# Output projection, second norm and feed-forward as one program, and modulation slabs loaded at once

## The edit

The modulation weights: five slabs get memory of their own, and all eight are asked for at the start; each product is written to four groups of 32 rows, whose sums are added by a product with a picking matrix that also turns them; the bias comes in with the other vectors. VectorE scales five blocks of hT, ScalarE three. Projection, norm and feed-forward become one program with a new order of the last products and turns; the part of 2 hidden blocks comes first. In the final norm tiles 0 to 5 are scaled by ScalarE and multiplied by the gain on GpSimd.

```diff
-ADA_FIRST = 8
+ADA_FIRST, ADA_OWN = 8, 5
...
+            for i in range(ADA_OWN):
+                sp.dma_start(own[:, i, :].rearrange("p (k n) -> p k n", k=KB),
+                             A["w_ada"][0, :, 256 * i:256 * i + 256].rearrange("(k p) n -> p k n", p=P)).then_inc(own_in[i], 16)
...
-            for k in range(4, KB):
+            for k in range(5, KB):
                 nc.scalar.activation(hT[:, k, 0:SEQ], hT[:, k, 0:SEQ], ACT.Identity, bias=K.modT[:, 0, k, 0:1],
...
+            def turn_mod(i):
+                pe.wait_ge(summed, i + 1)
+                pe.wait_ge(picked, 4)
+                for b in (2 * i, 2 * i + 1):
+                    mm = nc.tensor.matmul(ps[:, MODT, 9 * b:9 * b + 9], mod[:, P * b:P * b + P], pick[:], start=True, stop=True)
+                return mm
...
-                    mm = nc.tensor.matmul(ps[0:9, SUMS + i % 2, 0:256], cT[:, k, 0:9], slab_of(K, n)[:, k, :],
-                                          start=(k == 0), stop=(k == KB - 1))
+                    r = 32 * (k % 4)
+                    mm = nc.tensor.matmul(ps[r:r + 32, SUMS + i % 2, 0:256], cT[:, k, :], w[:, k, :],
+                                          start=(k < 4), stop=(k >= 4))
...
 def ffn_parts():
-    return [(f, min(FPART, FB - f)) for f in range(0, FB, FPART)]
+    short = FB % FPART
+    return [(0, short)] + [(f, FPART) for f in range(short, FB, FPART)]
...
-def project_out_and_norm(K, W, merged, x, hi, lo, source):
+def out_and_ffn(K, W, merged, x, hi, lo, hidden, source):
...
-    seq += [(2, 0), (0, SUM), (1, SUM), (2, 1), (2, 2), (3, 0), (3, 1), (3, 2), (2, 8), (3, 8)]
-    seq += [(s, t) for t in range(3, 7) for s in (2, 3)]
-    seq += [(2, SUM), (3, SUM), (2, 7), (3, 7)]
+    seq += [(2, 0), (0, SUM), (1, SUM), (2, 1), (2, 2), (2, TT), (3, 0), (2, 3), (3, 1), (3, TT), (2, 4), (3, 2), (2, SUM), (3, SUM),
+            (2, 5), (3, 3), (2, 6), (3, 4), (2, 7), (3, 5), (3, 6), (3, 7)]
...
+    tile_at = [0, 1, 2, TT, 3, 4, 5, 6, 7]
+    turn_behind = {(2, 4): 0, (3, 2): 1, (2, 5): 2, (2, 6): 3, (2, 7): 4, (3, 6): 5, (3, 7): 6}
...
+    norms = [0, 1, TT, 2, 3, 4, 5, 6, 7]
+    on_pool = [t < 6 for t in norms]
...
+            for i, t in enumerate(norms):
+                if on_pool[i]:
+                    pool.wait_ge(y_scaled, sum(on_pool[:i + 1]))
+                    nc.gpsimd.tensor_tensor(x[:, t, :], x[:, t, :], fg, ALU.mult).then_inc(pool_done, 1)
...
+                if on_pool[i]:
+                    act.wait_ge(inv, i + 1)
+                    nc.scalar.activation(x[:, t, :], x[:, t, :], ACT.Copy, scale=stat[:, 3, t:t + 1]).then_inc(y_scaled, 1)
...
+                        if i < 3:
+                            pe.wait_ge(part_done, (NO - 2, NO, NO)[i])
+                            pe.wait_ge(h_split, (3, 6, TT)[i])
+                        if i == 2:
+                            pe.wait_ge(act_half, TT)
+                            pe.wait_ge(dve_half, TT)
+                            pe.wait_ge(extra, 4)
...
+                            if i == 0:
+                                turn(7 + h)
...
-                dve.wait_ge(inv, i + 1)
-                v.scalar_tensor_tensor(x[0:r, t, :], x[0:r, t, :], stat[0:r, 3, t:t + 1], fg[0:r, :],
-                                       ALU.mult, ALU.mult).then_inc(done, 1)
+                if not on_pool[i]:
+                    dve.wait_ge(inv, i + 1)
+                    v.scalar_tensor_tensor(x[0:r, t, :], x[0:r, t, :], stat[0:r, 3, t:t + 1], fg[0:r, :],
+                                           ALU.mult, ALU.mult).then_inc(dve_done, 1)
```

More of the change, by code:

```diff
@@ L72, in add @@
         span[name][1] = len(slabs)
-    for i in range(ADA_FIRST):
+    for i in range(ADA_OWN, ADA_FIRST):
         add("ada", (k8(0), cols(A["w_ada"], 256 * i, 256)))
@@ L126, in first_norm @@
     first, last = K.span["ada"]
-    n_slabs = last - first
+    n_slabs = ADA_FIRST
     SUMS, VECS, MODT, TURNS = 0, 2, 3, 4
@@ L134, in first_norm @@
         cT = K.cT
-        mod = sb("mod", [9, 2 * D])
+        mod = sb("mod", [P, 2 * D])
+        pick = sb("mod_pick1", [P, 9])
+        own = sb("ada_slabs", [P, ADA_OWN, SLAB])
+        own_in = [K.sem(f"ada_slab_in{i}") for i in range(ADA_OWN)]
         vec_rows = sb("vec_rows", [P, 2, P])
@@ L140, in first_norm @@
         stat = sb("n1stat", [P, 4, 9])
-        c_in, vec_in, mod_b, x_in = K.sem("c_in"), K.sem("vec_in"), K.sem("mod_bias_in"), [K.store_sem(f"x_in{t}") for t in range(9)]
+        c_in, vec_in, picked, x_in = K.sem("c_in"), K.sem("vec_in"), K.sem("mod_pick1_step"), [K.store_sem(f"x_in{t}") for t in range(9)]
         silu_done, cT_ps, cT_done = K.sem("c_silu_done"), K.sem("cT_in_psum"), K.sem("cT_done")
@@ L240, in _ @@
             v.tensor_copy(cT[:, :, 0:9], ps[:, VECS, 0:72].rearrange("p (k s) -> p k s", k=KB)).then_inc(cT_done, 1)
+            v.tensor_copy(pick[:], K.ident[:, 0:9]).then_inc(picked, 1)
+            for q in range(1, 4):
+                dve.wait_ge(picked, q)
+                v.tensor_tensor(pick[:], pick[:], K.ident[:, 32 * q:32 * q + 9], ALU.add).then_inc(picked, 1)
             divide(0)
@@ L263, in _ @@
             dve.wait_ge(low_moved, TT)
-            for k in range(4):
+            dve.wait_ge(high_moved, TT)
+            for k in range(5):
                 v.tensor_scalar(hT[:, k, 0:SEQ], hT[:, k, 0:SEQ], K.modT[:, 1, k, 0:1], K.modT[:, 0, k, 0:1],
@@ L305, in _ @@
                     t += 1
-                n = first + i
-                pe.wait_ge(*ring_landed(K, n))
+                if i < ADA_OWN:
+                    pe.wait_ge(own_in[i], 16)
+                    w = own[:, i, :].rearrange("p (k n) -> p k n", k=KB)
+                else:
+                    n = first + i - ADA_OWN
+                    pe.wait_ge(*ring_landed(K, n))
+                    w = slab_of(K, n)
                 if i >= 2:
@@ L310, in _ @@
                 for k in range(KB):
-                    mm = nc.tensor.matmul(ps[0:9, SUMS + i % 2, 0:256], cT[:, k, 0:9], slab_of(K, n)[:, k, :],
-                                          start=(k == 0), stop=(k == KB - 1))
+                    r = 32 * (k % 4)
+                    mm = nc.tensor.matmul(ps[r:r + 32, SUMS + i % 2, 0:256], cT[:, k, :], w[:, k, :],
+                                          start=(k < 4), stop=(k >= 4))
                 mm.then_inc(prod, 1)
-            pe.wait_ge(vec_in, 80)
+                if i:
+                    turn_mod(i - 1)
+            pe.wait_ge(vec_in, 96)
             tr(ps[:, VECS, 0:120], vec_rows[0:120, 0, :], K.ident[0:120, 0:120])
[L316 to L322, removed]
+            tr(ps[:, VECS, 120:168], vec_rows[0:48, 1, :], K.ident[0:48, 0:48]).then_inc(vec_ps, 1)
+            turn_mod(n_slabs - 1).then_inc(modT_ps, 1)
 def project(K, hT, T):
@@ L2441, in _ @@
                     v.tensor_tensor(to, part[:, u % 2, :], to, ALU.add).then_inc(done, 1)
-def project_out_and_norm(K, W, merged, x, hi, lo, source):
+def out_and_ffn(K, W, merged, x, hi, lo, hidden, source):
     nc, A, ps = K.nc, K.A, K.ps
-    first = W.span["out"][0]
+    first, ffn_first = W.span["out"][0], W.span["ffn"][0]
     shift, scale = K.modT[:, 2, :, :], K.modT[:, 3, :, :]
     SUM = 9
-    seq = [(0, t) for t in range(9)] + [(1, 8)] + [(1, t) for t in range(8)]
-    seq += [(2, 0), (0, SUM), (1, SUM), (2, 1), (2, 2), (3, 0), (3, 1), (3, 2), (2, 8), (3, 8)]
-    seq += [(s, t) for t in range(3, 7) for s in (2, 3)]
-    seq += [(2, SUM), (3, SUM), (2, 7), (3, 7)]
+    seq = [(0, t) for t in range(9)] + [(1, TT)] + [(1, t) for t in range(TT)]
+    seq += [(2, 0), (0, SUM), (1, SUM), (2, 1), (2, 2), (2, TT), (3, 0), (2, 3), (3, 1), (3, TT), (2, 4), (3, 2), (2, SUM), (3, SUM),
+            (2, 5), (3, 3), (2, 6), (3, 4), (2, 7), (3, 5), (3, 6), (3, 7)]
+    NO = len(seq)
@@ L2454, in project_out_and_norm @@
     upto = {x: i + 1 for i, x in enumerate(seq)}
[L2455 to L2460, removed]
+    added_by = {x: sum(1 for s, t in seq[:i + 1] if t != TT) for i, x in enumerate(seq)}
@@ new lines, in out_and_ffn @@
+    tile_at = [0, 1, 2, TT, 3, 4, 5, 6, 7]
+    turned_by = [sum(1 if t == TT else 2 for t in tile_at[:i + 1]) for i in range(9)]
+    halves_by = [sum(1 for t in tile_at[:i + 1] if t < TT) for i in range(9)]
+    turn_behind = {(2, 4): 0, (3, 2): 1, (2, 5): 2, (2, 6): 3, (2, 7): 4, (3, 6): 5, (3, 7): 6}
+    divided_behind = {(2, 3): 0, (3, TT): 1, (2, SUM): 2, (2, 5): 3, (2, 6): 4, (2, 7): 5, (3, 6): 6, (3, 7): 7}
+    moved_behind = {(3, 2): 0, (2, 5): 1, (3, 3): 2, (3, 4): 3, (3, 5): 4, (3, 7): 5}
@@ L2461, in project_out_and_norm @@
+    parts = ffn_parts()
+    downs = [(0, t) for t in (0, 1, 2, 3, 4, TT, 5, 6, 7)] + [(1, TT)] + [(1, t) for t in range(TT)]
+    norms = [0, 1, TT, 2, 3, 4, 5, 6, 7]
+    on_pool = [t < 6 for t in norms]
+    a_hi, a_lo = hidden[:, 0:FPART, :], hidden[:, FPART:2 * FPART, :]
     with ExitStack() as ctx:
@@ L2464, in project_out_and_norm @@
         gate = sb("o_gate", [P, 2, D])
```

(198 more changed lines are left out.)

213 lines of the change are left out of this document (26 added, 187 removed).

## What the kernel has to compute

```python
def layer(x, c, pos, conv_state, ssm_state, attend, p):
    mod = (jax.nn.silu(c) @ p['w_ada'] + p['b_ada'])[:, None, :]
    sh1, sc1, g1, sh2, sc2, g2 = jnp.split(mod, 6, axis=-1)
    h = rmsnorm(x, p['norm1_g']) * (1 + sc1) + sh1
    ...
    merged = (jax.nn.sigmoid(gs) * (y_ssm @ p['w_proj_ssm'])
              + jax.nn.sigmoid(ga) * (y_attn @ p['w_proj_attn']))
    x = x + g1 * (merged @ p['w_out'])
    h2 = rmsnorm(x, p['norm2_g']) * (1 + sc2) + sh2
    gate, up = jnp.split(h2 @ p['w_ffn_in'], 2, axis=-1)
    x = x + g2 * ((jax.nn.silu(gate) * up) @ p['w_ffn_out'])
    return x, (k, v, ki, new_conv, new_ssm)
# y = rmsnorm(x, final_g); 1024 prompt tokens and 8 samples, width 1024, hidden 2816, all float32
```

## The kernel as it stood

| what | value |
|---|---|
| profiled execution, its span | 2903.71 us, 2902.0 us |
| TensorE busy over the span | 2731.9 us (94%) |
| 0 to 62 us: TensorE busy, DMA share | 43.27 us, 0.80 |
| DMA in full slices (share 0.99) of the first 64 us | about 310 to 410 GB/s |
| 2010 to 2118 us: TensorE busy, granted clock | 82.19 us, 0.90 |
| 2118 to 2849 us: TensorE | busy throughout in the stretches read |
| 2860 to 2902 us: TensorE, VectorE busy | 22.55 us, 32.80 us |
| 96 adds of down products to x (L2829): median, longest | 0.693 us, 3.739 us |

### One profiled run, no edit

The page is one execution under the profiler, slowest core; times in us unless marked ns, Lnnn a source line. Parts: engine busy times, 40 slices in busy tenths (PEclk is TensorE's granted clock), DMA queues, the critical chain, the costliest instruction groups (busy, mean ns, idle before and its releaser), DMA issues. The chain is left out here.

```text
span 2902.0 us, 40422 instructions
## 1 busy us (share of the span) xinstructions
PE 2731.9 (94%) x16247; PEld 2313.3 (80%) x16247; DVE 1517.7 (52%) x2754; ACT 678.5 (23%) x1430; POOL 804.5 (28%) x475
## 2 busy tenths in 40 slices
PE   7999999997999898999979989998789999999997
PEld 4888656665788578999956679998788989898985
DVE  3313399923555377667369953644724242424246
ACT  3121211114676121121157731101210000000001
POOL 0000440004320044434336543322332223322220
PEclk9999999997999689999989999999989999999998
DMA  7120234531000354333257554322121111112011
GB/s 225 33 73 22 67 108 144 161 101 33 23 16 9 87 161 151 125 124 125 81 148 201 153 171 139 109 81 96 30 73 44 44 44 44 44 44 59 30 44 59
DMA packets 296356, 256.07 MB, mean 88 GB/s; under 512 B 21376, under 2 KB 274680, under 8 KB 296075
## 3 DMA queue, kind: packets, MB, share of 16 engines
q1 hardware_dynamic: 263096, 188.66, 22.0%
q10 hardware_dynamic: 25936, 56.36, 5.3%
q0 software_dynamic: 7136, 8.46, 1.0%
HBM read 189.53 MB, written 64.02 MB: 87 GB/s over the span
## 5 line engine op out<-in xcount | busy, mean ns | idle before, releaser
L2259 PE MATMUL ps<-h_lo,w_hi 128*128 128x344 f32 x1472 | 471.3, 320 | 4.9 <-PEq L2461 4.9
L2261 PE MATMUL ps<-h_hi,w_lo 128*128 128x344 f32 x1472 | 470.1, 319 | 0.0
L2260 PE MATMUL ps<-h_hi,w_hi 128*128 128x344 f32 x1472 | 470.0, 319 | 0.0
L2238 POOL CAST w_hi<-ring 128x2048 fp32r<-128x2048 f32 (+1 forms) x50 | 97.1, 1943 | 767.4 <-PE ps L2261 702.9
L2259 PEld LDWEIGHTS ps<-h_lo,w_hi 128*128 128x128 f32 x1472 | 277.3, 188 | 5.6 <-issue 5.3
L2261 PEld LDWEIGHTS ps<-h_hi,w_lo 128*128 128x128 f32 x1472 | 277.1, 188 | 0.0
L2260 PEld LDWEIGHTS ps<-h_hi,w_hi 128*128 128x128 f32 x1472 | 276.7, 188 | 0.3
L2259 PE MATMUL ps<-s_h_lo,s_w_hi 128*128 128x344 f32 x792 | 258.2, 326 | 2.4 <-ACT z_block L1590 2.4
L2260 PE MATMUL ps<-s_h_hi,s_w_hi 128*128 128x344 f32 x792 | 253.0, 319 | 0.0
L2261 PE MATMUL ps<-s_h_hi,s_w_lo 128*128 128x344 f32 x792 | 252.9, 319 | 0.0
L477 PE MATMUL ps<-ring,hT 128*128 128x256 f32 (+3 forms) x1152 | 237.5, 368 | 5.9 <-PEq L129 5.9
(11 more groups left out here) (435 smaller groups left out, 5170.1 us busy)
## 6 DMA issues: line engine op xcount, KB each, us to landing
ring<-in_w_ada SPq DMA_DIRECT2D x24, 1024.0 KB, 7.5
ring<-in_w_in SPq DMA_DIRECT2D x23, 1024.0 KB, 5.7
ring<-in_w_ffn_in SPq DMA_DIRECT2D x44, 512.0 KB, 5.1
ring<-in_w_in SPq DMA_DIRECT2D x24, 512.0 KB, 8.4
s_post<-post ACTq DMA_DIRECT2D x24, 512.0 KB, 2.9
post_chunk<-s_post SPq DMA_DIRECT2D x32, 384.0 KB, 3.8
ring<-in_w_ffn_out SPq DMA_DIRECT2D x10, 1024.0 KB, 5.0
s_sig<-sig ACTq DMA_DIRECT2D x16, 516.0 KB, 6.8
```

Of the source, the lines that this page charges most:

```text
L2238: self.nc.gpsimd.tensor_copy(hi, raw).then_inc(self.hi_done, 1)
L2259: nc.tensor.matmul(out, ah, bl, start=(i == 0), stop=False)
L2260: nc.tensor.matmul(out, ah, bh, start=False, stop=False)
L2261: mm = nc.tensor.matmul(out, al, bh, start=False, stop=(i == len(terms) - 1))
```

## Measured

The edit saved 1.4% of the run time.

The kernel after takes 2865.18 us (median of 4 runs, 2861.93 to 2867.54) beside 2905.79 us before: a ratio of 0.9862, 95% interval 0.9846 to 0.9878, so about 40 us less. The profiled execution took 2863.35 us, its span is 2861.6 us.

What follows compares the result with a forecast made beforehand. The prediction took TensorE, 94% busy, to bound the kernel and its idle time as what can be won. Gains of 16 at the start, 17 plus 2 in the middle and 9 at the tail sum to 44 us: 2862 us, range 2844 to 2879.

Steps and rivals of the forecast that it cites:

- The bound: Whole kernel: TensorE bounds it at 94% busy, so its idle time at first norm, feed-forward step and tail can be won.
- The start: First norm to projection: grouped products unload TensorE, DMA lands at about 37 us, projection at about 45; 16 us gained.
- The middle: Output projection to feed-forward: of 25.8 us TensorE waits, 17 gained by early samples' turn, late last turns, no border.
- 2 more for the clock: Output projection to feed-forward: 2 us more gained from a TensorE clock that was 0.90 there.
- GpSimd's splits: Output projection to feed-forward: waits on these splits will leave some of the 25.8 us; 17 taken as gained.
- The tail: Kernel's end: long part last, TensorE about 2.9 us a tile, ScalarE about 3, against VectorE's 3.14; 9 us gained.
- The other side: Start, early turns and tail: strongest way to a slower kernel, about 2918 us; slower by over 0.2% given 0.02.
- starved token tiles: Kernel's start: token tiles starve behind eight slabs, so the start gains nothing; part of the slower case, about 2918 us.
- stalling early turns: Output projection to feed-forward: early turns stall TensorE as much as before; part of the slower case, about 2918 us.
- six blocked adds: Kernel's end: GpSimd blocks an add in each of six tail tiles for 2 us; part of the slower case.

## Review

### Why the prediction was right, and where its terms were off

The forecast was 2862 us, in a range of 2844 to 2879, and faster; the kernel takes 2865.18 us. The main cause of the 40 us is TensorE's idle time taken away at two places, with faster modulation products at a third. About 20 us come from the step from output projection to feed-forward, 16 of them from hiding the second norm's last tiles behind the first feed-forward products (with the border between the programs put back alone, the kernel was about 17 us slower, and the stage 16.2 us longer). About 11 us come from the start, and none of them is left without the modulation products in four row groups (with these alone undone the kernel was about 12 us slower, and the projection began at 61.95 us, exactly as before, in place of 50.83). Nearly 7 us come from waiting for token tiles one by one at the entry to the output projection (with one wait for all nine, about 7 us slower). Sum by stages: 11.1 + 6.8 + 20.4 + 2.4 - 0.3 = 40.4 us, as measured. That the prediction's sum, 44, came so close is luck in part: one missed term (6.8) and two that were too large (by 4.9 and 6.6) nearly cancel.

**The bound: right.** The prediction looked for TensorE's idle time at three places. Between the first projection product and the merge's last add, where nothing was forecast, nothing moved (1905.6 and 1905.9 us).

**The start, 16 us forecast: mechanism right, size too large (11.1).** The forecast said that grouped products take some 20 us off TensorE and that the DMA then ends the first norm at about 37 us. The products did shrink, from 3.62 to 1.07 us a slab where TensorE ran at its full clock. The Trainium skill, TensorEngine Tiling (Array Packing), section Overview, puts the gain of four tiles at up to 4 times; the trace agrees, with 3.4 times. The landing was the mis-sized step: the last slab was asked for at 26.9 us and took 13.6, so it landed at about 40.5 us and not at 37. In the four other profiles that leave this start as it is, TensorE waits 1.35 to 1.42 us for that slab and begins on it at 40.1 to 40.5 us; in the kernel after itself, at its lower clock, it comes to it at 40.65 without a wait. Of the 3.5 us, 1.1 are in the sum, which took eight slabs of 1024 KB for 8 MB where they are 8.4; the rest falls to the end of that landing, where the DMA share was 0.68 from 38 to 40 us and 0.13 in the next two. The steps from there to the projection, forecast at 8 us, took 10.2 (40.65 to 50.83); some 1.3 of that is TensorE's clock, which had fallen by then (below). Asking for all slabs at once is the smaller part: with the ring of three put back the projection began at 54.49 us, 7.5 of the 11.1 us still gained, and without the row groups the early requests gained nothing.

**The entry, not forecast: 6.8 us.** The change also gives each token tile of the output projection a semaphore of its own (`x_in` becomes a list of nine, in lines that the cut diff leaves out); the prediction passed over it. Before, VectorE sat 6.7 us until the last of nine tiles had landed, and TensorE stood for 5.2 us behind the split of the third tile, which VectorE does only after that wait. One wait for all nine, put back alone, brought the wait back at 6.9 us.

**The middle, 17 us forecast and 2 more for the clock: right, 20.4 measured.** The waits of 25.8 us fell to 8.1, which is 17.7, and TensorE's busy time in the stage fell by 2.6 us, with a granted clock of 0.97 in place of 0.89. What the prediction left for GpSimd's splits is there, 2.0 us ahead of the second hidden product. It did not say how the gain divides: about 16 us are the hidden last tiles, and 4 are left for the new order with the samples ahead, which was not tried by itself.

**The tail, 9 us forecast: wrong in size, 2.4 measured, which is no more than this stage varies by.** The step that failed is taking 9 us from TensorE's idle time. The prediction's own numbers (TensorE needs about 2.9 us a tile, ScalarE's chain of square, root and scale about 3, in place of 3.14) give 1 to 2 us over nine tiles, and no term says how the rest was to come out of that idle time. The cadence did come down, from 3.14 to 2.84 us, by ScalarE's chain. But GpSimd's product held one early add for 2.69 us in place of 0.69, and ScalarE, which now scales six tiles as well, is idle for less than half a microsecond a tile from 2843 us on and finishes later behind the last product: 12.5 us from there to the end in place of 9.9. TensorE makes its last product about 13 us ahead of the end, as before, and idles for 16.5 of the last 42 us, not far from the 19.5 of before. With the final norm on VectorE alone the stretch from its first square to the end took 34.5 us in place of 37.1, so the move to GpSimd and ScalarE cost about 2.5 us. The held add had two inputs in SBUF and overlapped GpSimd's product (2831.13 to 2833.54 us). That such adds wait for GpSimd is also in the Trainium skill, GPSIMD Engine Reference, section 1. Specifications (shared SBUF interfaces, contention with VectorE's instructions that have two SBUF inputs); the trace agrees, and the products with the gate, which read PSUM beside one SBUF input, don't wait: 0.67 to 0.69 us throughout. Each half of the tail's change, undone alone, left the whole time where it was within the noise (ratio 0.9866 with VectorE alone and 0.9868 with the short part last, beside 0.9862), and the kernel before, which has neither half, needs 775.2 us for the last stage against 772.8.

**The other side.** The strongest way to a slower kernel needed starved token tiles, stalling early turns and six blocked adds. The token tiles did not starve: the last of the eight full ones was turned at 30.2 us, before the change at 35.2. The samples' early turn no longer shows a wait, and in the tail one add was blocked by 2 us and two products with the gain by 0.5 to 0.6, not six adds.

### What to carry to other kernels

Look at the border between two programs stage by stage: a last tile's chain over three engines that ends in a wait of TensorE is hidden by giving TensorE products of the next stage that need only the earlier tiles, and that was worth more here than all work on the final norm. A wait on one semaphore for many loads is read from the profile as idle time "until DMA" of the last of them, and it went away here when each load got its own. Moving work off the engine that paced the tail gained nothing here, since the engines that took it had no slack to the end: follow the time from the first tile to the last store, not the cadence alone.

### What the runs showed that was not expected

TensorE's granted clock at the start fell to its lower level (0.50, which is 1.2 GHz of 2.4) with the grouped products, in the kernel after from 36 us on, although the engine is recorded as busy without a gap there. The stretch of 34 to 45 us, by the view of stretches (us, busy us and instructions of TensorE, its weight loads, VectorE, ScalarE, GpSimd; clock, DMA share, GB/s), of the kernel after and of the one with one-group products:

```profile
34.00:45.00 11.00, 11.00 (x86) 6.44 (x78) 2.04 (x6) 0.00 (x0) 0.00 (x0) 0.57 0.65 178
```
```profile
34.00:45.00 11.00, 11.00 (x61) 5.20 (x60) 2.46 (x6) 1.26 (x4) 0.00 (x0) 1.00 0.56 162
```

With one group the clock stayed at 1.00 from 18 to 52 us. With four the engine waits more: in the kernel after it stood 2.6 us for the second slab ahead of 21 us, ran at 0.50 from 22 to 28 us, at 1.00 from 30 to 34, and fell again with no wait over 0.3 us in between. In the four other profiles with the same start it stood about 1.4 us for the last slab. In three of them it ran that slab at the lower level, in the fourth still at the higher (the last slab's products, TensorE, with the border put back and then with the final norm on VectorE alone):

```profile
40.47 1.94 PE L335 MATMUL ps<-ring,cT 128*32 128x256 f32 x16 [1.42 <-DMA ring<-in_w_ada]
```
```profile
40.33 1.07 PE L335 MATMUL ps<-ring,cT 128*32 128x256 f32 x16 [1.38 <-DMA ring<-in_w_ada]
```

From there to the projection it took 10.2 us at the lower level, in the kernel after and in those three, and 8.9 in the fourth, where the projection began at 49.23 us. So the fall of the clock is worth about 1.3 us of the 5 that the start missed, and it varies between runs of one program; what it hangs on was not tried.
